# Experts: part of the down rows' low part made on GpSimd instead of VectorE

### Which function is being tuned?

```python
def swiglu(x, wg, wu, wd):
    return (jax.nn.silu(x @ wg) * (x @ wu)) @ wd

def moe_swiglu(x, router, wg, wu, wd):
    ...
    for e in range(N_EXPERTS):
        out = out + gates[:, e:e + 1] * swiglu(xt, wg[e], wu[e], wd[e]).astype(jnp.float32)
    return out.reshape(B, S, D).astype(x.dtype)
```

### What does the change do?

In the experts VectorE makes columns 0 to 1279 of each `lo_b` tile, and GpSimd columns 1280 to 2047, for chunks 0 to 86 of 88 (the last one stays whole on VectorE). GpSimd's instruction waits for `hi_b` as VectorE's does. TensorE waits for GpSimd's semaphore `s_bloshare` between the two halves of the down products. The fetches of token rows stand in GpSimd's queue in front of the share of each expert's chunk 2. A branch keeps the old order of the fetches for the case in which some expert has more than 128 tokens.

```diff
+LO_B_SHARE = 1280
...
+                def enter_rest(c):
+
+                    if sparse:
+                        pe.wait_ge(s_bloshare, c.at(1))
+
                 def down(c, e, j):
                     enter(c)
                     for kk in range(2):
+                        if kk:
+                            enter_rest(c)
                         for tt in range(tiles):
                             mm = part(c, kk, tt, e, j)
                     return mm
...
                         turn(c.next())
+                        enter_rest(c)
                         part(c, 1, 0, e, j).then_inc(s_bused, 1)
...
-                    nc.vector.tensor_tensor(lo_b[:, slot, :], src, hb[:, :].bitcast(F32),
+                    w = LO_B_SHARE if sparse and not spare else 2048
+                    nc.vector.tensor_tensor(lo_b[:, slot, 0:w], src[:, 0:w], hb[:, 0:w].bitcast(F32),
                                             ALU.subtract).then_inc(s_blo, 1)
...
-            def rows_of_experts():
+            def rows_of_experts(b0):
...
+                def fetch(count, before):
+
+                    g.wait_ge(s_token, count)
+                    if before is not None:
+                        g.wait_ge(s_picked, before * 16)
                     g.indirect_dma_start(out=picked[:, :], out_offset=None, in_=x_rows,
...
+                def share(k):
+
+                    slot, cs = (b0 + k) % 2, slice(LO_B_SHARE, 2048)
+                    g.wait_ge(s_bhi, b0 + k + 1)
+                    nc.gpsimd.tensor_tensor(lo_b[:, slot, cs], raw_b[:, slot, cs], hi_b[:, cs].bitcast(F32),
+                                            ALU.subtract).then_inc(s_bloshare, 1)
+
+                g.wait_ge(s_crowd, 1)
+                full = g.value_load(crowded[0:1, 0:1], min_val=0, max_val=1)
+                with g.If(full < 1):
+                    for k in range(N_EXPERTS * N_FCH - 1):
+                        e, j = k // N_FCH, k % N_FCH
+                        if j == 2 and e + 1 < N_EXPERTS:
+                            fetch(e + 1, e if e else None)
+                        share(k)
+                with g.If(full > 0):
+                    for e in range(1, N_EXPERTS):
+                        fetch(e, e - 1 if e > 1 else None)
```

More of the change, by code:

```diff
@@ L325, in program @@
         s_blo = sem("s_blo")
+        s_bloshare = sem("s_bloshare")
         s_bused = sem("s_bused")
@@ L3233, in _ @@
                 if i == 1:
-                    rows_of_experts()
+                    rows_of_experts(N_FCH)
                 layer_norm()
```

### What did one profiled run look like?

The page is one execution under the profiler, slowest core; times in us unless marked ns, Lnnn a source line. Parts: engine busy times, 40 slices in busy tenths (PEclk is TensorE's granted clock), DMA queues, the critical chain, the costliest instruction groups (busy, mean ns, idle before and its releaser), DMA issues.

```text
span 2549.7 us, 32401 instructions
## 1 busy us (share of the span) xinstructions
PE 2484.2 (97%) x11877; PEld 2036.2 (80%) x11877; DVE 1782.9 (70%) x1782; ACT 1394.3 (55%) x1524; POOL 207.3 (8%) x285
## 2 busy tenths in 40 slices
PE   8899999999999999999999999999999999999998
PEld 7778877877888888887788787878888888787887
DVE  4764557888989989989755667785555556778554
ACT  4544444676777777777543554554444445454543
POOL 3000021000000000000141100010004210000000
PEclk9999999999999999999999999999999999999999
DMA  7355444799999999999785443355548644335551
GB/s 271 116 217 195 181 136 161 281 364 349 357 359 358 372 364 355 372 363 355 254 264 204 145 177 134 140 207 203 192 161 256 217 159 172 152 133 197 197 193 66
DMA packets 89577, 595.83 MB, mean 234 GB/s; under 512 B 11616, under 2 KB 11760, under 8 KB 22016
## 3 DMA queue, kind: packets, MB, share of 16 engines
q1 hardware_dynamic: 77760, 558.99, 57.8%
q0 software_dynamic: 11712, 35.43, 4.9%
HBM read 588.09 MB, written 6.29 MB: 233 GB/s over the span
## 4 chain that ended last, share of the span: by engine, by line
PE 74%; DVE 12%; DMA 5%; ACT 4%; issue 4%; POOL 1%; SPq 0%; DVEq 0%; ACTq 0%; POOLq 0%; PEldq 0%
PE pp L656 16%; PE pp L658 16%; PE pp L657 16%; PE acc L656 6%; PE acc L658 6%; PE acc L657 6%; DVE lo_a L2779 2%; DMA raw_a<-in_moe_gu 2%; DMA raw_b<-in_moe_wd 2%; PE tp L896 2%; DVE lo_a L2261 1%; PE acc L1036 1%; ACT hi_a L1573 1%; PE tp L668 1%; ACT hi_a L1634 1%
## 5 line engine op out<-in xcount | busy, mean ns | idle before, releaser
L656 PE MATMUL pp<-hi_a,uT_hi 128*128 128x512 f32 (+1 forms) x2140 | 854.5, 399 | 5.7 <-DVE rows L2271 1.5
L658 PE MATMUL pp<-hi_a,uT_lo 128*128 128x512 f32 (+1 forms) x2140 | 833.7, 390 | 0.0
L657 PE MATMUL pp<-lo_a,uT_hi 128*128 128x512 f32 (+1 forms) x2140 | 831.9, 389 | 0.0
L2261 DVE TENSOR_TENSOR lo_a<-raw_a,hi_a 128x2048 fp32r<-128x2048 f32 x282 | 649.6, 2304 | 129.4 <-ACT hi_a L1634 128.8
L1634 ACT ACTIVATE hi_a<-raw_a 128x2048 fp32r<-128x2048 f32 x282 | 538.0, 1909 | 28.6 <-DMA raw_a<-in_moe_gu 28.2
L656 PEld LDWEIGHTS pp<-hi_a,uT_hi 128*128 128x128 f32 x2140 | 403.2, 188 | 88.3 <-issue 7.8
L658 PEld LDWEIGHTS pp<-hi_a,uT_lo 128*128 128x128 f32 x2140 | 402.7, 188 | 86.2
L657 PEld LDWEIGHTS pp<-lo_a,uT_hi 128*128 128x128 f32 x2140 | 403.8, 189 | 76.7
L657 PE MATMUL acc<-lo_b,hT_hi 128*128 128x512 f32 x792 | 308.2, 389 | 0.0
L2298 DVE TENSOR_TENSOR lo_b<-raw_b,hi_b 128x2048 fp32r<-128x2048 f32 x115 | 263.5, 2291 | 45.4 <-ACT hi_b L1657 45.1
L656 PE MATMUL acc<-hi_b,hT_hi 128*128 128x512 f32 x572 | 224.1, 392 | 3.9 <-DVE lo_b L2298 3.6
(11 more groups left out here) (300 smaller groups left out, 2710.7 us busy)
## 6 DMA issues: line engine op xcount, KB each, us to landing
raw_a<-in_moe_gu SPq DMA_DIRECT2D x176, 1024.0 KB, 6.7
raw_a<-in_ffn_w_gu SPq DMA_DIRECT2D x88, 1024.0 KB, 6.7
raw_b<-in_moe_wd SPq DMA_DIRECT2D x87, 1024.0 KB, 8.5
raw_a<-in_w_in SPq DMA_DIRECT2D x70, 1024.0 KB, 6.8
raw_b<-in_ffn_w_down SPq DMA_DIRECT2D x44, 1024.0 KB, 4.9
raw_a<-in_ffn_gu SPq DMA_DIRECT2D x22, 1024.0 KB, 6.7
raw_a<-in_w_out SPq DMA_DIRECT2D x16, 1024.0 KB, 6.0
raw_a<-in_w_branch SPq DMA_DIRECT2D x12, 1024.0 KB, 6.1
```

Of the source, the lines that this page charges most:

```text
L656: nc.tensor.matmul(out_ap, l_hi, r_hi, start=start, stop=False, skip_group_check=True)
L657: nc.tensor.matmul(out_ap, l_hi, r_lo, start=False, stop=False, skip_group_check=True)
L658: return nc.tensor.matmul(out_ap, l_lo, r_hi, start=False, stop=stop, skip_group_check=True)
L2261: ins = nc.vector.tensor_tensor(lo_a[:, slot, cs], raw_a[:, slot, cs], hi_a[:, slot, cs].bitcast(F32), ALU.subtract)
```

### How fast was the old version?

| | |
|---|---|
| time, median of 3 | 2548.41 us (2547.66 to 2550.72) |
| the profiled execution: its time, its span | 2551.49 us, 2549.7 us |
| busy over the span: TensorE, VectorE, ScalarE, GpSimd | 97%, 70%, 55%, 8% |
| 700 to 1100 us (inside the experts), transfers | busy 0.93, 361 GB/s |
| the same stretch: TensorE's waits for VectorE | 4.4 us in 8 waits |
| `lo_b` instruction of VectorE, 128x2048, all stages | x143, 115 of them at a mean of 2291 ns |
| outputs of two consecutive experts split by VectorE | at 866.71 and 962.58 us |
| GpSimd additions of bias and mask (second block), 128x512 | x16, 1.297 to 2.641 us, median 1.314 |

### What happened to the run time?

The edit cost 0.96% of the run time.

| | before | after |
|---|---|---|
| time, median of 6 runs of each | 2551.08 us (2547.66 to 2553.14) | 2575.07 us (2571.61 to 2579.54) |
| the profiled execution: its time, its span | 2551.49, 2549.7 us | 2575.41, 2573.5 us |
| first `lo_b` of the experts to the last split of an output (start to start) | 472.25 to 1242.1 us | 472.94 to 1265.6 us |

The ratio is 1.0096, 95% interval 1.0083 to 1.011: the change costs 24 us. Nearly all of it lies in the experts: from their first `lo_b` to their last `y_lo` it is 769.9 us before and 792.7 us after, 22.8 of the 23.8 us by which the span grew.

A forecast was written before the change was run, and what follows sets the result against it. TensorE bounds, only just. Added VectorE work of 39 to 53 us per 46 chunks, against 40.6 free less 11 unusable, leaves 10 to 23, or 18 to 45 over 87; taking 34 gives 2582 us, range 2556 to 2608.

The forecast's parts named there:

- TensorE bounds the experts only just: In 400 us mid-experts TensorE is busy 396.25 us and VectorE 359.41 us, leaving VectorE 40.6 us free.
- the two engines stop each other: GpSimd and VectorE exclude each other: beside a GpSimd addition of 1.34 us, VectorE's subtraction took 3.86 us, not 2.29.
- The new work on VectorE's order: Per chunk, GpSimd's 1.7 to 2.0 us land on VectorE, less 0.86 saved: net 0.85 to 1.15 us more.
- The free time of VectorE that can take up added work: VectorE has roughly 0.9 us free per chunk in the experts, of which 0.25 us was estimated unusable.
- the forecast of 34 us: Loss over 87 chunks of the experts, chosen within 18 to 45 us; slower had a chance of 0.86.
- the upper half of its sum: Extra work in an expert's first chunks no longer finds slack, so 34 us out of 18 to 45.
- TensorE's wait for GpSimd in the middle of the products: TensorE's wait between the halves of the products should rarely end last; no size was given.
- The strongest other way: Engines interfere little, VectorE's freed 0.86 us removes TensorE's few waits: about 2543 us; chance of faster 0.06.

### Why was the prediction right?

The main cause: a GpSimd subtraction and a VectorE subtraction whose operands lie in SBUF exclude each other, so that one runs and the other waits. With GpSimd's instruction left out (and TensorE reading other columns of `lo_b` for the missing ones) the kernel took 2541.35 us in place of 2575.07; with a fill that only writes in its place, 2538.9 us; with the whole `lo_b` back on VectorE and a GpSimd subtraction on data that nobody uses beside it, 2598.19 us. With VectorE at full width and only the waits and the order of the queues kept, 2550.57 us, the time of the kernel before (2550.09 us). So the loss of 24 us is 33 us for GpSimd's instructions, less 9 us of gain from the narrower one on VectorE.

This is what the Trainium skill states on its page "SBUF — State Buffer", section "Who interferes with whom": a VectorE instruction with two SBUF inputs contends with a GpSimd instruction that reads SBUF, not with one that only writes, and the one that comes second is blocked for the whole of the other. The trace agrees: GpSimd came 0.04 us second and ended 1.70 us after VectorE's `lo_b`; the next VectorE instruction was held 1.25 us; in 18 of 87 chunks GpSimd came first, took 1.85 us, and VectorE's `lo_b` took about 3.2 us in place of 1.49; the fill of 0.74 us held nothing.

Point by point:

- That TensorE bounds the experts only just, with VectorE at 359.41 of 400 us, held. With 0.80 us taken from VectorE in each chunk and nothing given to GpSimd the kernel gained 9 us, and in 400 us in the middle of the experts TensorE was busy 396.25 us before and 399.92 us in the kernel with fills. There was little to win.
- That the two engines stop each other, read from two overlaps in the second block, was right and carried the forecast of slower.
- The new work on VectorE's order was put at 1.7 to 2.0 us of GpSimd less 0.86 us saved, so 0.85 to 1.15 us per chunk. GpSimd's instruction took 1.85 us where it came first and ended 1.70 us after `lo_b` where it came second; the narrower `lo_b` saved 0.80 us, 2.29 us for 2048 columns less 1.49 for 1280. In the 72 chunks where `lo_a` follows `lo_b` directly, the chain from the start of the one to the end of the other grew from 4.49 to 5.32 us, by 0.83: the lower end of the forecast. Over 86 chunks, those with the merging included, it grew by only 0.71. This term was too large. The Trainium skill, page "GPSIMD Engine Reference", section "3.1 Elementwise — side-by-side cycle accounting", has 4497 ns for a GpSimd float32 addition of 2048 columns, by which 768 columns are an estimated 1.69 us in proportion; the trace has 1.85 us for the instruction where nothing held it, and the measured figure is the one that counts.
- The free time of VectorE that can take up added work was put at 0.9 us less 0.25 that cannot be used, so 0.65 us per chunk. Measured as the growth of the chain less what reached the end of the kernel, it was about 0.43 us in the change and 0.59 us in the kernel with VectorE at full width and a GpSimd subtraction beside it. This term was too large as well, and the two errors partly cancel: that the forecast of 34 us came within 10 us of the measured 24 is in part luck.
- The forecast was set in the upper half of its sum because VectorE has extra work in an expert's first chunks (picking tokens, splitting and merging outputs). That this work would push the loss to the upper half was wrong. Over the first seven experts the first six chunks (from `lo_b` to `lo_b`) took 54.6 us before and 55.6 us after, 0.16 us more each, with single experts between 0.8 us less and 1.9 us more; the last five took 42.5 and 44.1 us, 0.31 us more each. So the first chunks lost less. The trace shows one reason: two of them hold VectorE's merging, which reads one input from PSUM and takes 1.28 us with GpSimd's subtraction beside it as without. In eight of these 14 chunks the chain got 0.33 us shorter, not longer. How much of the difference this makes was not measured.
- That TensorE's wait for GpSimd in the middle of the products would rarely end last held: it did so twice, for 2.6 us, and the kernel with this wait and no work on GpSimd took 2550.57 us, as long as the kernel before.
- The strongest other way, 2543 us if the engines did not interfere, had the time nearly right for a case that was not there: with the fills and without any work on GpSimd the kernel took 2538.9 and 2541.35 us.

How the loss reaches TensorE: in VectorE's queue the `rows` of the next chunk stand behind the held `lo_a`; TensorE's turning of the rows waited 11.1 us for them before and 29.2 us after, counted over matmuls and weight loads, which overlap. The refill of `raw_a` hangs on the same `lo_a` (in one chunk it was issued at once after its end and landed 6.8 us later), but ScalarE's waits for that transfer hardly changed, 28.2 us before and 27.3 us after. The split between the two was not measured by a run.

### What carries over to other kernels?

Before work goes from VectorE to GpSimd, look in the trace for places where the two already overlap, and compare the durations there with the same instruction alone: 3.86 us beside 2.29 is a warning that the columns will be paid for at GpSimd's rate and still block VectorE. What counts is which operands are read from where, not how busy GpSimd is: a fill that reads nothing held nobody, and VectorE's merging with one input in PSUM was not held by GpSimd's subtraction. Here moving 37% of a tile's columns made VectorE busy for longer (1782.9 to 1824.2 us). And ask first what the relief is worth at all: taking the columns away for nothing gained 0.4%.

### What did the runs show of the hardware that was not expected?

GpSimd's indirect fetch of the token rows also took longer beside a longer VectorE subtraction, though it computes nothing. Two timelines, VectorE and GpSimd in the kernel with the narrower `lo_b` and no share on GpSimd:

```profile
1068.35 1.49 DVE L2313 TENSOR_TENSOR lo_b<-raw_b,hi_b 128x1280 fp32r<-128x1280 f32 x1
1069.76 1.28 DVE L2253 SCALAR_TENSOR_TENSOR merged<-acc,stat,merged 128x1024 f32<-128x1024 f32 x1
```

```profile
1069.17 1.54 POOL L3196 DMA_INDIRECT picked<-x_rows,token_at  x1 [94.05 <-DVE token_at L2218]
```

The fetch ends at 1070.71, 0.87 us after `lo_b`. In the kernel before the same fetch began at 1073.48, took 2.35 us and ended 0.88 us after a `lo_b` that ran from 1072.66 to 1074.95. Over seven fetches the mean is 1455 ns with the narrow `lo_b` and 2246 ns with the wide one: the difference, 0.79 us, is that of the two `lo_b` (0.80 us). The kernels with other work on GpSimd agree: 1458 ns with the fills and the narrow `lo_b`, 2255 and 2265 ns in the two with the wide one. The fetch reads its row numbers from SBUF, which fits what the subtractions showed, but no run changed that alone. Its rows are needed much later; in the change it also puts off GpSimd's share of that chunk by 2.4 us. What this costs was not measured.
